# Index weights in the keys' output, K outside for the recurrence's first outputs, the last norm's factor by token

### What does this kernel compute?

```python
def dsa_attention(q, k, v, q_idx, k_idx, w_idx):
...
        logits = jnp.einsum('bqhd,bsd->bqhs', qib, k_idx, preferred_element_type=jnp.float32)
        score = jnp.einsum('bqhs,bqh->bqs', jax.nn.relu(logits), wb.astype(jnp.float32)) * idx_scale
        score = jnp.where(admissible[None], score, -jnp.inf)
        _, sel = lax.top_k(score, k_top)
...

def mixer_ab(h, w_in, pool_w, pool_b, pool_scale, w_out):
    z = h @ w_in
...
    q, k, v, qi, ki, wi, u = jnp.split(z, cuts, axis=-1)
...
    a_out = dsa_attention(q.reshape(heads), k.reshape(heads), v.reshape(heads),
                          qi.reshape(Bsz, T, IDX_HEADS, IDX_DIM), ki, wi)
    b_out = multiscale_pool(u, pool_w, pool_b, pool_scale)
    return jnp.concatenate([a_out, b_out], axis=-1) @ w_out

def mixer_cd(h, positions, w_in, q_norm_g, w_q_up, kv_norm_g, w_kv_up,
             conv_w, conv_b, wa, ba, wx, bx, lam, w_out):
...
    d_out = rg_lru_branch(x_lru, y_gate, conv_w, conv_b, wa, ba, wx, bx, lam)
    return jnp.concatenate([c_out, d_out], axis=-1) @ w_out

def rms_norm_2(x, g):
    xf = x.astype(jnp.float32)
    y = xf * lax.rsqrt(jnp.mean(xf * xf, axis=-1, keepdims=True) + RMS_EPS)
    return (y * g.astype(jnp.float32)).astype(x.dtype)
```

### Which lines change?

The run for the index weights goes: its 16 columns stand in the same output as the index keys, which are no longer in there twice. Two small matmuls with a piece of the identity turn the weights to tokens, VectorE copies them, and a DMA moves the keys to the upper 64 rows. The first mixer's queries and keys use wide products. The recurrence's first four outputs are made together with K outside, without the dummies (`occupy`) ahead of them. In the last heads' norm GpSimd adds 13 of the 16 tiles of squares and TensorE the other three. The last norm's factor is worked out for one column a token (`sums_by_token`, `factors_by_token`) and spread over the rows by a matmul (`spread`).

```diff
                 self.tail = last or kind == "m"
 
         FFN = {l: [Run(64, KT, "f", "H", "ffn", l, wide=True), Run(16, FF_T, "f", "HID", "m", wide=True)] for l in (0, 1)}
-        RUNS_INDEX = [Run(9, KT, "f", "H", "f", AB_QI), Run(2, KT, "v", "H", "v", AB_WI)]
-        RUN_U, RUN_Q, RUN_K = (Run(8, KT, "f", "H", "f", at) for at in (AB_U, AB_Q, AB_K))
+        RUN_INDEX = Run(9, KT, "f", "H", "f", AB_QI)
+        RUN_U = Run(8, KT, "f", "H", "f", AB_U)
+        RUN_Q, RUN_K = (Run(8, KT, "f", "H", "f", at, wide=True) for at in (AB_Q, AB_K))
         RUN_V = Run(8, KT, "q", "H", "q", AB_V)
         RUN_POOLED, RUN_HEADS = Run(16, UB, "f", "POOLED", "part"), Run(16, UB, "f", "HEADS", "m")
         RUN_LRU = Run(16, UB, "f", "LRU", "part")
@@ -156,8 +157,7 @@
         def schedule(e):
 
             e.first_norm()
-            for r in RUNS_INDEX:
-                e.run(r)
+            e.run(RUN_INDEX)
             e.index()
             e.run(RUN_U)
...
-        first = sum(r.n for r in (*RUNS_INDEX, RUN_U, RUN_Q, POOL_RUN, RUN_K, RUN_V, RUN_POOLED, RUN_HEADS))
+        first = sum(r.n for r in (RUN_INDEX, RUN_U, RUN_Q, POOL_RUN, RUN_K, RUN_V, RUN_POOLED, RUN_HEADS))
         second = sum(r.n for r in (*FFN[0], RUN_C, RUN_X, Q_RUN, KN_RUN, KV_RUN, LRU_RUN, RUN_Y, RUN_LRU, FIRST_HEADS, LAST_HEADS))
         UP_OUTPUTS = first, first + second
         SUMMED_ADDED = (0, 1, 3, 5, 7, 9, 10)
+        ADDED = (15, 15, 15, 13, 15, 15, 15)
...
         FIRST_UNITS = ((0,), (1, 2), (3,)) + ((),) * 5
         FINAL = ((0, 4), (4, 4), (8, 4), (12, 2), (14, 2))
 
         def lead_banks(o0):
 
             return [BANK[4], BANK[5], BANK[6], BANK[(o0 + 3) % BANKS]]
+
...
+            def lead_lru(u0, o0):
+                banks = lru_banks(o0)
+                pe.wait_ge(sem("bank_free"), o0)
+                for h in range(4):
+                    pe.wait_ge(sem("lo_done"), u0 + h + 1)
+                    order = [(kk, o) for kk in (0, 1) for o in range(BANKS)] if h < 3 else \
+                            [(kk, o) for o in range(BANKS) for kk in (0, 1)]
+                    for kk, o in order:
+                        k = 2 * h + kk
+                        if o == 0:
+                            pe.wait_ge(sem("lru_lo"), k + 1)
+                        last = product(banks[o], (u0 + h) % SPLIT, 4 * kk + o, *lru_halves(k), k == 0, k == UB - 1)
+                        if k == UB - 1 and o < BANKS - 1:
+                            last.then_inc(sem("lru_lead_out"), 1)
+                    last.then_inc(sem("unit_used"), 1)
+                    tick(c)
+
             def square_sums(tiles):
...
-                pe.wait_ge(sem("sq_added"), 15 * step_no(c, "added"))
-                mm(at(0), tokens_of(4, 0), ones[:, 0:1], start=True, stop=False)
-                pe.wait_ge(sem("sq_done"), 16 * step_no(c, "event"))
-                mm(at(0), tokens_of(3, 0), ones[:, 0:1], start=False, stop=True)
-                mm(at(1), tokens_of(4, 1), ones[:, 0:1], start=True, stop=False)
-                mm(at(1), tokens_of(3, 1), ones[:, 0:1], start=False, stop=True).then_inc(sem("summed"), 1)
+                n = step_no(c, "added")
+                pe.wait_ge(sem("sq_added"), added_until(n))
+                done = 16 * step_no(c, "event")
+                for t in (0, 1):
+                    mm(at(t), tokens_of(4, t), ones[:, 0:1], start=t == 0, stop=False)
+                for k in range(ADDED[n - 1], 16):
+                    pe.wait_ge(sem("sq_done"), done - 15 + k)
+                    for t in (0, 1):
+                        last = mm(at(t), tokens_of(k % 4, t), ones[:, 0:1], start=False, stop=k == 15 and t == 1)
+                last.then_inc(sem("summed"), 1)
 
             def spread(bank):
 
...
                     lead(r, u0, o0)
+                if r is RUN_LRU:
+                    lead_lru(u0, o0)
+                    led = BANKS
 
                 def step(i, j):
                     if r.form == "v":
...
                                 pe.wait_ge(sem("pool_lo"), k + 1)
-                            if r.src == "LRU" and isinstance(i, int) and i == 0 and j == 0:
-                                if k == 0:
-                                    occupy(BANK[o0 % BANKS], 7)
...
                 pe.wait_ge(sem("bank_free"), o0)
+                for t in (0, 1):
+                    last = mm(BANK[4][:, 16 * t:16 * t + 16], BIG[64:80, AB_MISC, t * P:(t + 1) * P], ident[64:80, 64:80],
+                              start=True, stop=True)
+                last.then_inc(sem("index_weights"), 1)
+                yield
+                yield
                 for n in range(32):
                     t, h = divmod(n, 16)
                     if n == 0:
                         pe.wait_ge(sem("keys_padded"), 1)
+                        pe.wait_ge(sem("keys_moved"), 16)
                     if n >= 4:
                         pe.wait_ge(sem("rectified"), n - 3)
                     mm(BANK[4 + n % 4][:, 0:P * (t + 1)], big(AB_QI + h // 2, t * P, (t + 1) * P),
...
 
+            def finish():
+                sums_by_token()
+                spread(BANK[c["output"] % BANKS])
...
+            def lead_lru(u0, o0):
+                for h in range(3):
+                    high(u0 + SPLIT + h, 0, 0)
+                    tick(c)
+                for o, bank in enumerate(lru_banks(o0)):
+                    if o < BANKS - 1:
+                        act.wait_ge(sem("lru_lead_out"), o + 1)
+                    else:
+                        act.wait_ge(sem("unit_used"), u0 + 4)
+                    A(M[:, o, :], bank[:, 0:T], ACT.Copy).then_inc(sem("bank_free"), 1)
+                high(u0 + SPLIT + 3, 0, 0)
+                tick(c)
...
-                if r.kind in ("v", "q") and r is not RUN_V:
+                if r is RUN_LRU:
+                    led = BANKS
+                    lead_lru(u0, o0)
+
...
+
                 act.wait_ge(sem("mean_sq"), step_no(c, "rstd"))
                 A(small(ROOT_COL, 2), small(MEAN_COL, 2), ACT.Sqrt).then_inc(sem("root"), 1)
+
...
+                c["side"] = later(1, scores(c["output"]))
+
+            def scores(o0):
+                act.wait_ge(sem("bank_free"), o0)
+                act.dma_start(BIG[64:128, AB_KI + 1, :], BIG[0:64, AB_MISC, :]).then_inc(sem("keys_moved"), 16)
+                yield from rest(3)
...
@@ -1422,9 +1484,8 @@
                             TT(X[:, k, :], X[:, k, :], TM[:, 8 + k % 2, :], ALU.add).then_inc(sem("x_new"), 1)
                         else:
                             halve(k, pre, pl)
-                    if p == 2 and c.get("owed"):
-                        low(c["owed"], 0, 0)
-                        c["owed"] = None
+                    if p in c.get("owed", ()):
+                        low(c["owed"].pop(p), 0, 0)
                     if p >= 3:
...
-                    if r is LAST_HEADS and m == r.n - 1:
-                        c["owed"] = u0 + SPLIT + (r.n * r.blocks // UB - 1)
+                    if r is LAST_HEADS and m in (r.n - 3, r.n - 1):
+                        c.setdefault("owed", {})[1 if m < r.n - 1 else 2] = u0 + SPLIT + ((m + 1) * r.blocks // UB - 1)
...
-                yield from rest(2)
+                yield from rest(3)
+                dve.wait_ge(sem("index_weights"), 1)
+                v.tensor_copy(tokens(AB_WI, 2)[:, :, 0:16], BANK[4][:, 0:32].rearrange("p (t h) -> p t h", t=2))\
+                    .then_inc(sem("keys_padded"), 1)
+                dve.wait_ge(sem("keys_padded"), 1)
+                yield
                 for n in range(32):
                     t, h = divmod(n, 16)
                     W = P * (t + 1)
...
 
             def lru_out():
                 gated(0, 4, 1)
+                low_half(0, 4, 1)
                 yield
                 gated(4, 7, 2)
-                low_half(0, 4, 1)
                 yield
                 gated(7, 8, 3)
...
-                scale()
+                factors_by_token()
                 dve.wait_ge(sem("gained"), KT)
+                dve.wait_ge(sem("spread"), step_no(c, "spread"))
+                rs = BANK[c["output"] % BANKS][:, 0:T].rearrange("p (a t) -> p a t", a=1)
                 for k, n in FINAL:
-                    TT(M[:, k:k + n, :], M[:, k:k + n, :], RS[:, :].rearrange("p (a t) -> p a t", a=1).broadcast_to([P, n, T]),
+                    TT(M[:, k:k + n, :], M[:, k:k + n, :], rs.broadcast_to([P, n, T]),
                        ALU.mult).then_inc(sem("final"), 1)
 
...
+                for k in range(ADDED[n]):
                     pool.wait_ge(sem("sq_done"), done + k + 1)
...
-    parts += [stream_led(qi), stream(np.concatenate([ki, ki], 1)), stream_pairs(pad(wi, 2 * P))]
+    parts += [stream_led(qi), stream(pad(np.concatenate([ki, wi], 1), P))]
```

More of the change, by code:

```diff
@@ L408, in program, with added_until @@
         SUMMED_ADDED = (0, 1, 3, 5, 7, 9, 10)
+        ADDED = (15, 15, 15, 13, 15, 15, 15)
+        def added_until(n):
+            return sum(ADDED[:n])
```

(53 more changed lines are left out.)

### What does the profiler show before the change?

How to read it: one execution, slowest core, us unless ns; L and a number is a source line. 1 busy time by engine, 2 the same in 40 slices (tenths; PEclk the granted TensorE clock), 3 DMA queues, 4 the chain that set the end, 5 groups by cost and what they waited for, 6 DMA issues and landing times.

```text
span 2806.9 us, 51383 instructions
## 1 busy us (share of the span) xinstructions
PE 2761.5 (98%) x18932; PEld 2519.8 (90%) x18932; DVE 1917.4 (68%) x2733; ACT 1373.1 (49%) x1931; POOL 518.6 (18%) x487
## 2 busy tenths in 40 slices
PE   8999999999999999999999999999999999999998
PEld 8998998888888899998888888899989989998987
DVE  6685578777744687668777754587676766667675
ACT  5434555445544457545454543453445554344553
POOL 1150025444411000022444421100000020000001
PEclk9999999999999999999999999999999999999999
DMA  7455445555555454444655555545545555554454
GB/s 251 162 168 185 150 145 186 186 185 187 177 194 185 152 173 159 141 145 154 190 183 186 184 188 187 165 159 165 179 152 166 165 187 166 166 178 155 162 167 141
DMA packets 132573, 482.69 MB, mean 172 GB/s; under 512 B 15040, under 2 KB 15296, under 8 KB 132288
## 3 DMA queue, kind: packets, MB, share of 16 engines
q1 hardware_dynamic: 130608, 475.06, 52.0%
q10 hardware_dynamic: 1808, 5.39, 0.6%
HBM read 477.25 MB, written 2.10 MB: 171 GB/s over the span
## 4 chain that ended last, share of the span: by engine, by line
PE 90%; DVE 5%; ACT 2%; POOL 2%; issue 1%; DMA 0%; DVEq 0%; ACTq 0%; POOLq 0%
PE BANK L462 32%; PE BANK L467 29%; PE BANK L468 15%; PE BANK L483 8%; DVE WLO L1363 2%; PE BANK L875 1%; ACT WHI L928 1%; PE BANK L547 1%; PE BANK L865 1%; PE BANK L474 1%; PE BANK L492 0%; PE BANK L887 0%; POOL M L2106 0%; DVE M L1850 0%; PE BANK L711 0%
## 5 line engine op out<-in xcount | busy, mean ns | idle before, releaser
L1363 DVE TENSOR_TENSOR WLO<-RING,WHI 128x1024 fp32r<-128x1024 f32 x902 | 1113.1, 1236 | 664.0 <-ACT WHI L928 657.4
L928 ACT ACTIVATE WHI<-RING 128x1024 fp32r<-128x1024 f32 x902 | 953.8, 1059 | 1102.5 <-PE BANK L468 533.7
L462 PE MATMUL BANK<-H,WHI 128*128 128x256 f32 x5184 | 953.8, 286 | 12.6 <-DVE H L1373 9.3
L462 PEld LDWEIGHTS BANK<-H,WHI 128*128 128x128 f32 x5184 | 812.2, 192 | 21.9 <-issue 15.5
L462 PE MATMUL BANK<-H,WLO 128*128 128x256 f32 x2592 | 734.4, 283 | 0.0
L467 PE MATMUL BANK<-H,WHI 128*128 128x512 f32 x2048 | 727.2, 400 | 3.0 <-DVE WLO L1363 3.0
L468 PE MATMUL BANK<-H,WLO 128*128 128x256 f32 x2048 | 574.9, 281 | 0.0
L467 PE MATMUL BANK<-BIGR,WHI 128*128 128x512 f32 x1536 | 541.9, 398 | 2.6 <-DVE BIGR L2005 2.6
L462 PEld LDWEIGHTS BANK<-H,WLO 128*128 128x128 f32 x2592 | 498.1, 192 | 0.0
L467 PEld LDWEIGHTS BANK<-H,WHI 128*128 128x128 f32 x2048 | 384.8, 188 | 99.5 <-issue 3.9
L468 PE MATMUL BANK<-BIGR,WLO 128*128 128x256 f32 x1536 | 430.5, 280 | 0.0
(11 more groups left out here) (295 smaller groups left out, 2345.7 us busy)
## 6 DMA issues: line engine op xcount, KB each, us to landing
RING<-w SPq DMA_DIRECT2D x902, 512.0 KB, 3.4
X<-xT ACTq DMA_DIRECT2D x4, 512.0 KB, 9.8
outT<-M SPq DMA_DIRECT2D x3, 512.0 KB, 3.0
TB<-tab ACTq DMA_DIRECT2D x1, 1216.5 KB, 5.5
V<-vec ACTq DMA_DIRECT2D x1, 644.0 KB, 8.3
TM<-BIG ACTq DMA_DIRECT2D x16, 32.0 KB
TM<-BIG ACTq DMA_DIRECT2D x8, 64.0 KB
outT<-M SPq DMA_DIRECT2D x2, 256.0 KB, 3.2
```

The source lines that it names most:

```text
L462: last = mm(bank[:, 0:T], wt[s][:, kk, :], x, start=start and n == 0, stop=stop and n == 2)
L928: A(WHI[at % SPLIT][:, :, :], RING[at % RAW][:, :].rearrange("p (k n) -> p k n", k=UB), ACT.Copy)\
L1363: TT(WLO[at % SPLIT][:, :, :], RING[at % RAW][:, :].rearrange("p (k n) -> p k n", k=UB), WHI[at % SPLIT][:, :, :].bitcast(f32), ALU.subtra ...
```

### How long did it take before?

| | |
|---|---|
| median of 3 runs (lowest, highest) | 2807.81 us (2806.49, 2809.21) |
| profiled execution: time, span | 2808.7 us, 2806.9 us |
| granted TensorE clock, mean | 0.997 |
| TensorE busy | 98% of the span, 18932 matmuls |
| VectorE busy | 68% |
| ScalarE busy | 49% |
| GpSimd busy | 18% |
| chain that ended last | TensorE 90%, VectorE 5%, ScalarE 2%, GpSimd 2% |

### What did the forecast say?

TensorE was taken to bound the kernel, busy for 98% of the span. The terms, 11.5 - 0.5 + 2 + 1.3 + 1 + 1 = 16.3 us saved, gave 2791.5 us, within 2787 to 2797 us.

### Did it help?

The edit hardly moved the run time (-0.46%).

The changed kernel took 2793.36 us (median of 14 runs, 2783.05 to 2797.53); the kernel before, in the same rounds, 2803.49 us (median of 14, 2796.59 to 2809.87). The ratio is 0.9954 with a 95% interval of 0.9942 to 0.9967: faster by 0.5%, or by 9 to 16 us. Both kernels spread over 13 to 14 us.

A forecast was written before the change was run, and what follows sets the result against it.

The forecast's parts named there:

- The run of its own for the index weights: Index weights' own run removed: four units, 96 matmuls, 32 products of 0.36 us, 11.5 us saved, all on the path.
- The small products that replace it: Small products that now turn the index weights around: they give back about 0.5 us.
- queries and keys: First mixer's wide products: 2.6 us saved over 256 products, half lost to more waiting for GpSimd's windows; 1.3 us remain.
- The recurrence: Recurrence's first four outputs: second wait covered (1.0 us), halves about 1 us sooner; 2 us less, unless a lower clock eats it.
- The last heads' norm: Last heads' norm: the 2.0 us wait for GpSimd's sum becomes a wait for the last square; 1 us less.
- The end: Kernel's end: 1.75 us reciprocal over 256 columns becomes one over two, diagonal and spread product added; about 1 us less.

### Why the time fell by less than the forecast sum

**The main cause of the gain.** The run of its own for the index weights, four units of the weights' stream with 96 matmuls at 0.12 us, is gone: 11.5 us of TensorE, which bounds the kernel. The forecast put this term at 11.5 us, and that held. With that run put back, and the index's side work with it in its former place, the ratio to the kernel before was 0.9993 (0.9974 to 1.0012), against 0.9954 (0.9942 to 0.9967) for the whole change: without it what is left of the gain lies within the runs' spread, and in the trace the run takes TensorE from 64.67 to 76.19 us. The small products that replace it take 0.55 us (73.48 to 74.03 us), as forecast.

**The step that failed: queries and keys.** The forecast took wide products (one matmul of 512 columns and one of 256 in place of three of 256) to save 2.6 us, half of it to vanish in the wait for GpSimd's windows, so 1.3 us to remain. Its reading of the windows held: with the weights' run put back, the wait for them grew from 1.4 to 2.8 us as the queries got shorter (in the changed kernel it was 0.9 us). It left out two things. The first is that the longer wait costs clock: in that same run the granted clock was 0.53 for 3.6 us behind the 2.8 us wait, some 1.4 us, and the stretch from the windows' input to the values was 0.9 us longer than before, with nothing left of the 1.3 us.

The second, and the larger, is that moving the index weights also moves the index's side work, the scores and the choice of the 64 keys, which runs a step at a time beside the weight units. The choice of the 64 keys starts two steps later against the weight units, and one of its parts, 1.4 us of VectorE, falls between the outputs of the pooling. TensorE then waits 3.6 us for a bank (an output buffer) ahead of the keys instead of 1.4 us, and behind that idle stretch the clock is granted at 0.50 for 5.9 us: nine products at 0.64 us instead of 0.35 us, 2.6 us more. From the first product of the windows' input to the values' first product the stretch grew by 4 us (8.1 us are left there of 11.5 us and of 0.7 us by which the trace was ahead at the start), where 0.8 us less was forecast (1.3 us less the 0.5 us of the small products). That the side work's place is the cause and not the wide form is shown from three sides: with the wide form kept and the side work in its former place the wait ahead of the keys was 1.1 us; with narrow queries and keys the wait was the same 3.63 us and the values began at 226.61 us instead of 226.66 us; with the choice of keys one step later and nothing else changed, the clock stayed up and the values began 3.2 us earlier, though TensorE's idle time in all was no less (5.2 us for 5.1 us). So what that later step gets back is the clock's, not the wait's. How much the clock costs differs from execution to execution: in the one execution with dummies put back at the recurrence, which is the same kernel up to there, the same 3.63 us wait was followed by five products at 0.64 us instead of nine, and from the keys' first product to the values' there were 46.8 us instead of 48.0 us. By whole times the later choice of keys is within the runs' spread (2793.33 us for 2793.36 us).

The Trainium skill, "TensorE: Matmul & The Clock Gate", Part 1, says that TensorE's clock is gated down to half when the engine has been idle; this trace agrees, with 0.50 behind the 3.63 us.

**The recurrence: right in kind, half in size.** Forecast were 2 us for making the recurrence's first four outputs together, with the warning that the clock may fall without the dummies, matmuls without use ahead of them. From the last product before it to the heads' first product the stretch went from 68.37 to 67.40 us: 1.0 us. The halves did come in time (1127.57 us, as TensorE got there), but all four banks are asked for at once and the fourth comes free at 1130.4 us, so that TensorE idled for 3.1 us, and the first four products took 0.64 us instead of 0.36 us, 1.1 us lost to the clock. With the seven dummies put back behind that wait the same stretch took 71.87 us: the wait is the bank's, and dummies behind it ran at a clock of 0.50 themselves and were lost. Ahead of the wait they weren't tried.

**The last heads' norm: undersized.** Forecast was 1 us, for the wait of 2.0 us for GpSimd's last addition less the wait for the last square. The stretch from the heads' last product to the feed-forward's first fell from 9.86 to 5.99 us, and by the end of the feed-forward's first four outputs 3.2 us of it were left (12.8 us less 9.5 us). The wait went from 2.0 to 0.2 us. Before, the clock fell behind it: it was granted at 0.55 from 1253.9 to 1261.5 us, over the sums, the dummies and the spreading matmul; now it is at 1.00 over the same work (1242.2 to 1248.1 us). So about half of the 3.9 us was the half clock behind the wait, which the forecast put at nothing; this is read from the traces, and no run tested it by itself.

**The end: oversized.** Forecast was 1 us. The reciprocal went from 1.75 to 0.17 us, but the factor's diagonal and its spreading matmul came on the path, that one at 1.19 us behind two idle stretches of 1.14 us. From the last square's product to the multiplication there are 3.04 us (2780.39 to 2783.43 us) where there were 3.43 us (2795.16 to 2798.59 us): 0.4 us.

**The sum.** Forecast were 16.3 us, counted from 2807.81 us. The two traces differ by 15.2 us, and that holds 0.7 us at the start and about 1.6 us in one hybrid layer's last run (products of 0.347 us for 0.353 us), which no line of the change touches. The ratio gives 12.9 us (9.3 to 16.3 us), the medians 10.1 us. The medians also mix two groups: the fourteen times of the kernel before lie at 2796.6 to 2800.5 us (seven) and 2806.5 to 2809.9 us (seven), those after at 2783.1 to 2786.1 us (five) and 2791.4 to 2797.5 us (nine). Lower against lower and upper against upper the groups' medians differ by 14.6 and 15.1 us, as the two traces do, both of them in the upper groups; that the groups are the two paces of the wide products is argued, not shown. That 2793.36 us lay so near the forecast 2791.5 us was in part luck: the kernel before took 2803.49 us in these rounds, 4.3 us less than the forecast counted from, and too much at the queries, keys, recurrence and end was partly met by too little at the norm.

### What carries over to other kernels?

Taking a stage out of a schedule moves all side work that is counted in steps of that schedule: look where each piece lands, above all beside short stages whose banks the next stage needs. Price a wait of TensorE with what the clock does behind it: here 5.1 us of idle time with one piece of 3.6 us cost 2.6 us of clock on top in one execution and about half of that in another, a wait of 2.8 us cost 1.4 us, and 5.2 us in pieces of at most 2.3 us cost none. Where products with K outside need several banks, try asking for each bank at its first product, not for all at once, and put work that keeps the clock up ahead of the wait. Neither was tried here; but in the kernel before, seven dummies stood ahead of waits of 1.2 and 1.0 us, and the clock stayed at 1.00.

### What did the runs show of the hardware?

**Two paces of the wide products.** In the profiled executions the first feed-forward block ran at one of two paces, at a granted clock of 1.00 in both. The same 250 us of it, in the kernel before, and with the weights' run put back (us, then busy us and instructions of PE, PEld, DVE, ACT and POOL, granted clock, DMA share, GB/s):

```profile
450.00:700.00 250.00, 250.00 (x1417) 216.85 (x1416) 186.72 (x223) 125.14 (x156) 114.30 (x110) 1.00 0.59 188
```

```profile
450.00:700.00 250.00, 250.00 (x1445) 220.44 (x1444) 190.70 (x227) 127.53 (x159) 115.29 (x113) 1.00 0.57 191
```

1417 and 1445 matmuls, two for a product: 0.353 and 0.346 us by this count, 0.3533 and 0.3467 us from start to start. Nothing of the change touches that block; the changed kernel's profiled execution and the one with narrow queries and keys had 1417 as well, those with the choice of keys one step later and with the dummies put back 1444. Over the whole block 1536 products at 0.0066 us make some 10 us, as much as the change is worth by the medians and as the distance between the lower and the upper half of a kernel's times. What picks the pace was not found, and that it makes the spread is argued, not shown.

**VectorE beside GpSimd.** While GpSimd works on the windows, the wide form's reduction from PSUM (TensorE's output banks) keeps its time and its multiplication in SBUF (the core's working memory) doesn't; before, the multiplication read PSUM. After, and before:

```profile
134.50 0.68 DVE L1430 TENSOR_REDUCE BIG<-BANK 128x256 f32<-128x512 f32 x1
135.21 1.50 DVE L1525 TENSOR_TENSOR BIG<-BIG,RS 128x256 f32<-128x256 f32 x1
```

```profile
147.63 0.42 DVE L1464 TENSOR_TENSOR BIG<-BANK,RS 128x256 f32<-128x256 f32 x1
```

0.68 us is the reduction's usual time (0.69 us), 1.50 us more than three times the 0.42 us of the other. It is the longest of seven such multiplications beside GpSimd's work (0.42 to 1.50 us); with GpSimd idle the other nine of queries and keys took 0.42 to 0.43 us, and those that read PSUM before took 0.41 to 0.43 us with GpSimd at work and idle alike. The Trainium skill, "SBUF — State Buffer", "Who interferes with whom", says that a `tensor_tensor` with both inputs in SBUF contends with GpSimd's reads, while a reduction never does on this chip; the trace agrees.
